# Another order of product copies, first split and last join in the modulation stage of a hybrid attention/recurrence layer

## The diff under test

On ScalarE the copies of the last three modulation products go ahead of modulated blocks 3, 4 and 5, and the upper half of the first gate's weights goes behind block 5. On VectorE the lower half of those weights goes behind the finish of the last shift and scale. On TensorE the last join goes ahead of the first gate's block 0.

```diff
             modulate(2)
+            prod_copy(*MOD[5])
             modulate(3)
-            prod_copy(*MOD[5])
+            prod_copy(*MOD[6])
+            modulate(4)
+            prod_copy(*MOD[7])
+            modulate(5)
             split_hi(split_index("f", 0))
-            modulate(4)
-            prod_copy(*MOD[6])
-            modulate(5)
-            prod_copy(*MOD[7])
             modulate(6)
             modulate(7)
...
             h_parts(2)
             h_parts(3)
-            split_lo(split_index("f", 0))
             mod_finish(2)
             h_parts(4)
             h_parts(5)
             mod_finish(3)
+            split_lo(split_index("f", 0))
             h_parts(6)
             h_parts(7)
...
                 mod_product(MOD[o][1], 4, KB)
-            first_gate(0)
             mod_join(MOD[7][1])
-            for k in range(1, KB):
+            for k in range(KB):
                 first_gate(k)
```

## The computation

```python
mod = jax.nn.silu(c) @ w_mod[l] + b_mod[l]
shift, scale, gate = jnp.split(mod[:, None, :], 3, axis=-1)
mod_c = jax.nn.silu(c_ctx) @ w_mod[l] + b_mod[l]
h  = _rms(x, norm_gain[l]) * (1.0 + scale) + shift        # 512 latent tokens
hc = _rms(ctx, norm_gain[l]) * (1.0 + scale_c) + shift_c  # 256 context tokens
...
f_l = _log_forget(h @ _cols(W, "hgrn_f_fwd"), lb_f)       # 8 heads of 128 columns
b_l = _log_forget(h @ _cols(W, "hgrn_f_bwd"), lb_b)
q_h = jax.nn.silu(h @ _cols(W, "hgrn_q"))
...
x = x + gate * _merge(h, W, o_a, o_h, ...)                # attention and scan, both from h
```

## The kernel as it stood

| | before |
|---|---|
| median of 3 runs | 504.5 us |
| profiled execution: time | 503.91 us |
| profiled execution: span of the slowest core (core 1) | 502.4 us |
| spans of the 8 cores | 493.3 to 502.4 us |
| PE busy | 467.8 us, 93% of the span |
| DVE / ACT / POOL busy | 60% / 45% / 14% |
| chain that ended last: PE / DMA | 83% / 7% |

### One profiled run, no edit

One profiled execution on the slowest core, in us unless ns is written; L12 is line 12 of the kernel. 1 busy time (PEld: TensorE's weight loads), 2 busy tenths in 40 slices (PEclk: granted clock), 3 DMA queues, 4 the chain that ended last, 5 costly groups with the idle time before them and its releaser, 6 DMA issues.

```text
span 502.4 us, 8691 instructions; the slowest of 8 cores (493.3 to 502.4 us)
## 1 busy us (share of the span) xinstructions
PE 467.8 (93%) x3170; PEld 416.5 (83%) x3170; DVE 299.4 (60%) x476; ACT 227.0 (45%) x337; POOL 70.5 (14%) x80
## 2 busy tenths in 40 slices
PE   0775899899999999999999999999999999999997
PEld 0543699699898888989998999998777898889997
DVE  1355785957677799687385757565756200357581
ACT  3564636533543634454073635246546300447340
POOL 0011200000000000000459683234000000000000
PEclk9795799799999999999999999999999859999999
DMA  7999277453454433555404050500043179338900
GB/s 200 327 332 314 91 242 255 127 168 127 137 198 143 152 116 137 179 189 187 160 2 167 2 168 2 168 1 1 1 169 125 44 232 341 132 155 265 321 2 22
DMA packets 12745, 76.60 MB, mean 152 GB/s; under 512 B 1376, under 2 KB 1952, under 8 KB 5024
## 3 DMA queue, kind: packets, MB, share of 16 engines
q1 hardware_dynamic: 12704, 76.05, 45.3%
HBM read 75.79 MB, written 0.26 MB: 151 GB/s over the span
## 4 chain that ended last, share of the span: by engine, by line
PE 83%; DMA 7%; ACT 3%; DVE 3%; issue 3%; POOL 0%; SPq 0%; ACTq 0%; DVEq 0%; POOLq 0%
PE PS L459 16%; PE PS L460 15%; PE PS L461 15%; DMA wraw<-w_units 6%; PE PS L474 4%; PE PS L475 4%; PE PS L540 4%; PE PS L554 3%; PE PS L526 2%; PE PS L609 2%; PE PS L728 2%; DMA wraw<-w_f 2%; PE PS L608 2%; PE PS L800 2%; PE PS L801 2%
## 5 line engine op out<-in xcount | busy, mean ns | idle before, releaser
L1229 DVE TENSOR_TENSOR wsplit<-wraw,wsplit 128x2048 fp32r<-128x2048 f32 (+1 forms) x44 | 85.1, 1944 | 39.8 <-ACT wsplit L897 38.6
L897 ACT ACTIVATE wsplit<-wraw 128x2048 fp32r<-128x2048 f32 (+1 forms) x44 | 70.6, 1607 | 8.7 <-DMA wraw<-w_units 4.1
L459 PE MATMUL PS<-hT,wsplit 128*128 128x512 f32 (+1 forms) x192 | 71.7, 373 | 0.6 <-DVE hT L1272 0.6
L461 PE MATMUL PS<-hT,wsplit 128*128 128x512 f32 (+1 forms) x192 | 69.5, 362 | 0.0
L460 PE MATMUL PS<-hT,wsplit 128*128 128x512 f32 (+1 forms) x192 | 69.5, 362 | 0.0
L459 PE MATMUL PS<-wsplit,hT 128*128 128x256 f32 x192 | 55.3, 288 | 0.0
L461 PE MATMUL PS<-wsplit,hT 128*128 128x256 f32 x192 | 54.3, 283 | 0.0
L460 PE MATMUL PS<-wsplit,hT 128*128 128x256 f32 x192 | 54.3, 283 | 0.0
L474 PE MATMUL PS<-wsplit,hown 128*128 128x256 f32 x192 | 48.3, 290 | 1.6 <-POOL hown L1625 1.6
L475 PE MATMUL PS<-wsplit,hown 128*128 128x256 f32 x192 | 47.3, 285 | 0.0
L459 PEld LDWEIGHTS PS<-hT,wsplit 128*128 128x128 f32 x192 | 37.4, 195 | 7.7 <-issue 2.7
(11 more groups left out here) (254 smaller groups left out, 986.7 us busy)
## 6 DMA issues: line engine op xcount, KB each, us to landing
wraw<-w_units SPq DMA_DIRECT2D x47, 1024.0 KB, 6.4
wraw<-w_f SPq DMA_DIRECT2D x8, 512.0 KB, 3.9
wraw<-w_b SPq DMA_DIRECT2D x8, 512.0 KB, 3.5
xt<-tokens SPq DMA_DIRECT2D x3, 1024.0 KB, 13.7
wraw_more<-w_units SPq DMA_DIRECT2D x3, 1024.0 KB, 9.7
wraw_scan<-w_units SPq DMA_DIRECT2D x3, 1024.0 KB, 6.8
wraw_exp<-w_units SPq DMA_DIRECT2D x3, 1024.0 KB, 7.9
wraw_key<-w_units SPq DMA_DIRECT2D x2, 1024.0 KB, 12.5
```

Of the source, the lines that this page charges most:

```text
L459: mm(dst, xh, yh, start=first, stop=False)
L461: return mm(dst, xl, yh, start=False, stop=last)
L897: f(split_buffer(m)[:, 0, :, 0:w], raw_unit(n), ACT.Copy).then_inc(hi_ready, 1)
L1229: v.tensor_tensor(s[:, 1, :, 0:w], raw_unit(n), s[:, 0, :, 0:w].bitcast(F32), ALU.subtract).then_inc(lo_ready, 1)
```

## On the chip

The edit saved 0.8% of the run time.

The changed kernel took 500.09 us (median of 4 runs, 499.27 to 500.81), the kernel before 504.39 us beside it: ratio 0.992, 95% interval 0.9898 to 0.9943, faster by 0.8%. Run again on a second chip it took 499.22 us (median of 4 comparable runs) against 502.24 us (17 comparable runs), ratio 0.9952, interval 0.9926 to 0.9979: faster by 0.5%. In some executions, of either kernel, the cores of one die or of both are granted a lower clock and the time is some per cent longer; the comparable runs are the others. The profiled execution took 500.81 us, the span of its slowest core, now core 2, is 499.3 us.

What follows compares the result with a forecast made beforehand. The prediction took TensorE to bound most of the kernel, but a serial chain over ScalarE, VectorE and TensorE the changed stage; 1.1 + 1.6 + 1.5, about 4 us saved, gave 500.5 us, range 497.5 to 504.3.

Steps and rivals of the forecast that it cites:

- The chain: Modulation stage, 43 to 61 us: TensorE mostly waits for ScalarE, VectorE and TensorE in series; last block's lower half 4.4 us earlier.
- The sum: From the forward gate's end through the own products: 1.1 + 1.6 + 1.5, about 4 us saved.
- 1.1 us from the gate's end: Forward gate's matmuls on TensorE: they end near 58.3 us, against 59.4 before.
- 1.6 us from the wait ahead of the own products: Before the first own product: the own tokens' copy is ready early, which removes TensorE's 1.64 us wait.
- The last term: First own product: it runs on a busy TensorE at 2.4 GHz instead of 1.2, saving some 1.5 us.
- both halves of the backward gate's split some 4 us earlier: Behind the own products: the second half's weights and the backward gate's splits come about 4 us earlier.
- The load: Backward gate's weights on the DMA queue: issued near 51 instead of 45.74 us, landing by 56; if late, 507 us.
- all of it on the path, as TensorE is nearly full behind it: Kernel behind the changed stage: the whole gain of about 4 us reaches the end time.

## Afterwards

### Why the prediction was right in the stage, and where it missed behind it

**Main cause.** The first gate's weight split stood between two modulation steps on ScalarE and VectorE, where it waited 3.15 us for its load (on the slowest core) and held up the scales of blocks 4 and 5. Out of there, the last block is ready at 54.3 instead of 58.6 us and the backward gate starts at 62.6 instead of 66.7 us (medians of eight cores). With the split and the last join moved, and the product copies left in place, the backward gate starts at 61.4 us, and the cores that ran at the full clock near 400 us ended 5.3 us earlier than in the kernel before on the same chip: the moved split with the moved join is the cause, and the copies add nothing to it. With the copies moved alone the backward gate starts at 64.6 us, with the join alone at 64.5 us (both on a chip on which the kernel before was not profiled). With the join alone the time is unchanged (ratio 0.9998, interval 0.9977 to 1.002), yet those cores ended 1.8 us earlier, and the two own products ran at the high clock on all eight cores, so the join is worth something. Counted from the start of the first gate's split, the copies alone bring the backward gate 1.6 us nearer, and the join alone 1.3 us on cores whose own products had run at the low clock and 0.3 us on the others.

The split was not moved without the join, so what it brings by itself is not measured. The rows of core 2 of the changed kernel say what to expect, as an estimate: the gate's first block waits for the moved split and runs from 51.89 to 53.3 us, and a join left behind it would come some 6 us later than the 47.17 us of this kernel, and the last two blocks with it. By that the two moves belong together.

**The chain.** The prediction said that TensorE mostly waits from 43 to 61 us. On the slowest core it waits for nearly all of 43 to 48.4 us (busy for 0.24 of 5.40 us), but in the whole stretch it is busy for 10.6 of 18.0 us; no term of the sum rests on this. The prediction had the last join end at 47.3 us, the last block's lower half at 54.0 and the forward gate's matmuls run from 50.9 to 58.3 us. Measured medians are 47.3, 54.3, 50.9 and 58.7 us. This step held.

**The sum.** It was 1.1 us from the gate's end, 1.6 us from the wait ahead of the own products and 1.5 us from their clock. The medians give 1.1 us, 1.6 us (a gap from 59.8 to 61.3 us became none) and 1.3 us (from the first own product's start to the second one's end 5.2 us, now 3.9), and the backward gate starts 4.0 us earlier. The last term hung on the clock of that profile: six of its eight cores ran these products at the low clock, but in another profile with the same stage only three of eight did. The prediction also had both halves of the backward gate's split some 4 us earlier; the lower one ended 3.8 us earlier, the upper one started only 1.3 us earlier (59.34 instead of 60.65 us, medians), still ahead of its use. The Trainium skill ("TensorE: Matmul & The Clock Gate", Part 1) has the clock set by how busy the engine has lately been. The trace agrees here: after the unbroken run of gate matmuls PEclk is 1.00 from 58 to 63 us on all eight cores, where it was 0.66 to 0.77 from 60 to 65 us on six of eight before.

**The load.** The prediction named the backward gate's later load (51.7 instead of 45.7 us) as the risk, and expected it to land in time. It did: on core 2 the split that needs it started at 60.2 us with no wait for a DMA, and so on all eight cores.

**The step that failed: "all of it on the path, as TensorE is nearly full behind it".** TensorE is full behind it, but not at one clock. Near 400 us some cores are granted 1.2 GHz for some 14 to 17 us (twice the 6.8 to 8.6 us that they lose). It starts while TensorE is busy without a gap with matmuls of 1 and 64 columns, and lasts into the wide ones behind them. The time is that of the slowest of eight cores, nearly always one with this stretch. Of the cores without that stretch the whole gain reaches the end: 488.4 against 492.2 us on one chip (3.9 us between the unrounded medians), 5.3 us with split and join moved on another. The cores with it gain 2.7 and 1.6 us. After the change more cores fall into it (20 of 24 and 24 of 32 in the two sets of runs, 60 of 72 with split and join moved, against 83 of 168 and 62 of 136 before; 35 of 48 with the join alone, 37 of 64 with the copies alone), and in the profiles it lost most of them 8.5 instead of 6.8 us. So 500.09 us, close to the 500.5 us forecast, agrees in part by luck: the second chip gave 3.0 us (499.22 against 502.24 us), and the split and the join moved, which gave the stage the whole gain, 1.0 us (501.05 against 502.03 us).

That the unbroken run of narrow matmuls brings the stretch is shown: with 24 matmuls of 512 columns among them no core had it, in 10 runs of the kernel before and in the one comparable run of the changed one. The times were then 502.09 and 496.46 us, a gain of 5.6 us, the latter from a single run; the median core gained 3.7 us. What it is in the narrow ones is not separated: they have few columns, their operands are plain fp32 where the added ones are fp32r, and each brings a weight load. Why more cores fall after the change, and for longer, is not shown either: that they arrive earlier is what the variants have in common, but no run changed the arrival alone.

The prediction took the slowest core of one profile for the kernel. The list of all cores, with 493 to 495 us on six, 498.7 and 502.4 us on two, and the lower clock on those two, was where the second limit could have been seen.

### What to carry to other kernels

Work that waits for a load, and whose result is needed only later, does not belong between two steps of a serial chain over several engines: list what each engine does between them and move that behind the chain, even if it then comes later than before (here the lower half of the first gate's split came some 5 us later and the gate's matmuls started 0.3 us later), and look for what would then stand behind it in another engine's order, as the last join here. Before a gain is passed on to the end, compare the spans and clocks of all cores: if they fall into two groups, the slowest core has a second limit, and the time will show only a part. Of several small moves made together, test each alone, and each left out, in its stage's own marks, since the time of the slowest core can be too noisy to rank them (here 0.9976, 0.999 and 0.9998 with intervals 0.003 to 0.004 wide).

### What the hardware showed unexpectedly

The granted clock fell to 1.2 GHz with TensorE busy for 5.00 of 5.00 us, in a run of 16 matmuls of one column and 64 of 64 columns (fp32, 9.5 us at the high clock), and not on every core: on one core of the changed kernel the same rows ran at 2.4 GHz throughout (3.76 against 5.63 us for the first 32). The Trainium skill ("TensorE: Matmul & The Clock Gate", "Why this matters for your kernels") advises to leave no idle gaps between bursts of matmuls. In this place the rows show no gap, and the clock fell all the same: the busy share, 5.00 of 5.00 us on cores with the stretch and without, did not tell whether it would hold.

Twelve added matmuls of 512 columns, whose results nobody uses, did not make the changed kernel slower: 496.8 us, where it took 499.2 and 500.1 us without them on two other chips, and its ratio to the kernel before was 0.9896 (0.9832 to 0.9961) instead of 0.9952 and 0.992. Twenty-four left the kernel before at its time (ratio 1.0002, interval 0.9982 to 1.0021).

Moving one join of four small matmuls out from between the gate's blocks left the time as it was (ratio 0.9998), but the two products behind them ran at the high clock on all eight cores, in 4.2 us. In two profiles with the join between the blocks they took 5.5 us on nine of 16 cores, always behind a wait of 1.6 us for the own tokens' copy; with the join moved that wait was at most 1.3 us. But the seven other cores of the two profiles waited 1.3 to 1.6 us too and ran them in 4.2 us, so the wait alone does not decide it.
